# Attention probabilities turned by a product with a scaled diagonal that GpSimd makes, in a two-layer fp32 kernel

**Profiler page.** The page is one execution under the profiler, slowest core; times in us unless marked ns, Lnnn a source line. Parts: engine busy times, 40 slices in busy tenths (PEclk is TensorE's granted clock), DMA queues, the critical chain, the costliest instruction groups (busy, mean ns, idle before and its releaser), DMA issues.

```text
span 1727.5 us, 22490 instructions
## 1 busy us (share of the span) xinstructions
PE 1672.4 (97%) x7980; PEld 1370.3 (79%) x7980; DVE 695.5 (40%) x1149; ACT 628.5 (36%) x930; POOL 657.4 (38%) x282
## 2 busy tenths in 40 slices
PE   7999999999999999999999997899999999999997
PEld 6888888888886668888888886678888788887886
DVE  5333330225326755333331104946648341462232
ACT  5222331334235653333322214343533433344432
POOL 3444444443331014444444443333323224443444
PEclk9999999999999999999999996999999999999999
DMA  4322222243221002222322221222222112323222
GB/s 165 104 95 94 95 96 97 98 158 98 74 86 38 2 11 94 91 97 97 97 97 97 94 96 43 79 68 73 75 71 73 61 61 86 122 98 97 89 96 95
DMA packets 41954, 149.25 MB, mean 86 GB/s; under 512 B 4784, under 2 KB 4912, under 8 KB 41648
## 3 DMA queue, kind: packets, MB, share of 16 engines
q1 hardware_dynamic: 40112, 142.36, 24.6%
q10 hardware_dynamic: 1792, 6.19, 1.1%
HBM read 145.39 MB, written 2.10 MB: 85 GB/s over the span
## 4 chain that ended last, share of the span: by engine, by line
PE 71%; issue 20%; POOL 4%; DVE 3%; ACT 1%; DMA 0%; POOLq 0%; DVEq 0%; SPq 0%
PE ps L503 16%; PE ps L505 16%; PE ps L504 16%; PE ps L605 5%; PE ps L607 5%; PE ps L606 5%; POOL w_lo L449 4%; PE ps L762 1%; PE ps L776 1%; PE ps L786 1%; PE ps L1097 1%; PE ps L1095 1%; PE ps L524 1%; PE ps L1096 1%; PE ps L531 1%
## 5 line engine op out<-in xcount | busy, mean ns | idle before, releaser
L449 POOL TENSOR_TENSOR w_lo<-w_raw,w_hi 128x1024 fp32r<-128x1024 f32 x262 | 636.2, 2428 | 943.5 <-ACT w_hi L1131 934.7
L1131 ACT ACTIVATE w_hi<-w_raw 128x1024 fp32r<-128x1024 f32 x260 | 275.5, 1060 | 926.7 <-PE ps L505 712.9
L503 PE MATMUL ps<-h_hi,w_hi 128*128 128x512 f32 x1496 | 594.1, 397 | 10.7 <-POOL w_lo L449 6.5
L505 PE MATMUL ps<-h_hi,w_lo 128*128 128x512 f32 x1496 | 586.4, 392 | 0.0
L504 PE MATMUL ps<-h_lo,w_hi 128*128 128x512 f32 x1496 | 586.2, 392 | 0.0
L503 PEld LDWEIGHTS ps<-h_hi,w_hi 128*128 128x128 f32 x1496 | 283.3, 189 | 72.8 <-issue 9.0
L505 PEld LDWEIGHTS ps<-h_hi,w_lo 128*128 128x128 f32 x1496 | 283.1, 189 | 60.4
L504 PEld LDWEIGHTS ps<-h_lo,w_hi 128*128 128x128 f32 x1496 | 283.6, 190 | 58.0
L605 PE MATMUL ps<-hid_hi,w_hi 128*128 (+1 forms) x352 | 137.0, 389 | 0.0
L607 PE MATMUL ps<-hid_hi,w_lo 128*128 (+1 forms) x352 | 136.9, 389 | 0.0
L606 PE MATMUL ps<-hid_lo,w_hi 128*128 (+1 forms) x352 | 136.9, 389 | 0.0
(11 more groups left out here) (305 smaller groups left out, 1648.0 us busy)
## 6 DMA issues: line engine op xcount, KB each, us to landing
w_raw<-in_units SPq DMA_DIRECT2D x262, 512.0 KB, 3.3
x<-in_x SPq DMA_DIRECT2D x4, 512.0 KB, 6.4
w<-in_w ACTq DMA_DIRECT2D x1, 2048.0 KB, 7.7
out<-scr SPq DMA_DIRECT2D x8, 256.0 KB, 2.0
scr<-proj ACTq DMA_DIRECT2D x8, 128.0 KB, 3.0
inv_count<-in_inv_count ACTq DMA_DIRECT2D x1, 1024.0 KB, 4.9
const<-in_const SPq DMA_DIRECT2D x1, 770.0 KB, 9.9
q_sc<-in_row_const ACTq DMA_DIRECT2D x1, 512.0 KB, 3.6
```

Source lines behind the costliest of these rows:

```text
L449: nc.gpsimd.tensor_tensor(w_lo[:, slot, :], w_raw[:, slot, :], w_hi[:, slot, :].bitcast(F32), ALU.subtract).then_inc(w_lo_done, 1)
L503: nc.tensor.matmul(ps[:, bank, :], whi, hi[:, k, :], start=(n == 0), stop=False)
L505: mm = nc.tensor.matmul(ps[:, bank, :], wlo, hi[:, k, :], start=False, stop=(n == DC - 1))
L1131: nc.scalar.activation(w_hi[:, slot, :], w_raw[:, slot, :], ACT.Copy).then_inc(w_hi_done, 1)
```

**Old kernel.**

| | before |
|---|---|
| median of 3 runs | 1731.07 us |
| the profiled execution: time, span | 1729.24 us, 1727.5 us |
| busy share PE / DVE / ACT / POOL | 97% / 40% / 36% / 38% |
| attention, 532 to 634 us: slices 13 to 15 of 40 | PE at 9 tenths, POOL at 1, 0 and 1 |

**Task.**

```python
s = jnp.einsum('bqgrd,bkgd->bgrqk', qs, kw)
s = s - slopes[:, :, None, None] * dist_w            # causal mask where dist_w < 0
p_w = jax.nn.softmax(s, axis=-1)
o_win = jnp.einsum('bgrqk,bkgd->bqgrd', p_w, vw)
...
o = gb[..., 0:1] * o_cmp + gb[..., 1:2] * o_slc + gb[..., 2:3] * o_win
```

**Modification.** Four edits. VectorE no longer scales the probabilities; it makes the reciprocal alone. GpSimd makes for each pair and group a 128x128 diagonal, identity times reciprocal times gate, and TensorE turns the unscaled exponentials by a product with it in place of a transposition. The scores and the row maximum of pair 0 come one unit earlier in the projections (and its exponential, and head 0's bias), and the compressed branch's turns one unit later. The spread of the linear attention's root, and what follows it, start at pair 28 instead of 27, so that heads 2 and 3 are copied after the last pair.

```diff
+        diag = scr[:, 2 * RING, :].rearrange("p (n q) -> p n q", n=2 * NG)
...
+            def diagonals(m):
+                j, b, qt = PAIRS[m]
+                pool.wait_ge(rl_done, m + 1)
+                if m >= 2:
+                    pool.wait_ge(turn_ready, 2 * m - 2)
+                for g in range(NG):
+                    h = j + HPG * g
+                    nc.gpsimd.tensor_scalar(diag[:, 2 * (m % 2) + g, :], ident, psum_l[:, 2 * (m % RING) + g:2 * (m % RING) + g + 1],
+                                            gate_tok[:, qt, 3 * h + b + 1:3 * h + b + 2], ALU.mult, ALU.mult
+                                            ).then_inc(diag_done, 1)
             tails(U_FFN1, U_MIXOUT + 2)
+            for m in range(NPAIR):
+                diagonals(m)
             for h in range(GH):
                 pool.wait_ge(go_hi, h + 1)
...
-                    elif u == 16:
+                    elif u == 17:
                         turn_compressed(0)
-                    elif u == 18:
+                    elif u == 19:
                         turn_compressed(4)
                     elif u == 20:
+                        pe.wait_ge(kst_copied, 2)
+                        scores(0)
                         pe.wait_ge(pct_done[1], NH // 2)
                         turn_linear_values(0)
                     elif u == 21:
-                        pe.wait_ge(kst_copied, 2)
-                        scores(0)
                         scores(1)
...
-                        pe.wait_ge(prob_done, 2 * m + g + 1)
+                        pe.wait_ge(diag_done, 2 * m + g + 1)
...
-                            mm = nc.tensor.transpose(ps[:, 2 + g, at], prob[:, 2 * (m % RING) + g, at], ident)
+                            mm = nc.tensor.matmul(ps[:, 2 + g, at], prob[:, 2 * (m % RING) + g, at],
+                                                  diag[:, 2 * (m % 2) + g, :], start=True, stop=True)
...
-                    elif 27 <= m < 27 + GH:
-                        linear_spread(m - 27)
+                    elif m >= 28:
+                        linear_spread(m - 28)
...
-                    if m >= 29:
-                        linear_head(m - 29)
+                    if m >= 30:
+                        linear_head(m - 30)
                 load_root()
-                linear_head(GH - 1)
+                for h in range(2, GH):
+                    linear_head(h)
                 head_of(HPG - 1)
...
+                biases(0)
+                negative(0)
                 take(21, 22)
...
                 def finish(m):
...
                     nc.vector.reciprocal(psum_l[:, r:r + 2], psum_l[:, r:r + 2]).then_inc(rl_done, 1)
-                    dve.wait_ge(rl_done, m + 1)
-                    for g in range(NG):
-                        h = j + HPG * g
-                        nc.vector.tensor_scalar(prob[:, r + g, 0:w], prob[:, r + g, 0:w], psum_l[:, r + g:r + g + 1],
-                                                gate_tok[:, qt, 3 * h + b + 1:3 * h + b + 2], ALU.mult, ALU.mult
-                                                ).then_inc(prob_done, 1)
...
-                    elif 27 <= m < 27 + GH:
-                        linear_out(m - 27)
-
-                biases(0)
-                negative(0)
+                    elif m >= 28:
+                        linear_out(m - 28)
+
                 negative(1)
```

More of the change, by code:

```diff
@@ L292, in build @@
         kvc_done = sem("kvc_done")
-        cexp_ready, cexp_done, cprob_done = sem("cexp_ready"), sem("cexp_done"), sem("cprob_done")
+        cexp_ready, cexp_done, cdiag_done = sem("cexp_ready"), sem("cexp_done"), sem("cdiag_done")
         pct_done = [sem("pct_done_even"), sem("pct_done_odd")]
@@ L296, in build @@
         score_ready, neg_done, exp_done = sem("score_ready"), sem("neg_done"), sem("exp_done")
-        prob_done, turn_ready, prob_t_done = sem("prob_done"), sem("turn_ready"), sem("prob_t_done")
+        diag_done, turn_ready, prob_t_done = sem("diag_done"), sem("turn_ready"), sem("prob_t_done")
         pv_done, oc_done = sem("pv_done"), sem("oc_done")
@@ L737, in turn_compressed @@
             def turn_compressed(first):
-                pe.wait_ge(cprob_done, 1)
+                pe.wait_ge(cdiag_done, 1)
                 pe.wait_ge(tok_done, 2)
@@ L1267, in project @@
                         load_exponential()
+                        exponent(0)
                     elif u == 21:
-                        for m in range(2):
-                            exponent(m)
-                            linear_values(m)
+                        linear_values(0)
+                        exponent(1)
+                        linear_values(1)
             def linear_values(h):
@@ L1761, in beside_projections @@
                 chain.link(nc.vector.tensor_tensor(c_score, c_score, valid, ALU.mult))
-                nc.vector.tensor_tensor(sc3, sc3, rep_(c_sum[:, :]), ALU.mult).then_inc(cprob_done, 1)
+                nc.vector.tensor_tensor(sc3, sc3, rep_(c_sum[:, :]), ALU.mult).then_inc(cdiag_done, 1)
                 take(15, 17)
@@ L1768, in beside_projections @@
                     nc.vector.tensor_copy(pc_t[:, h, :], ps[0:NCMP, 4 + h % 4, :]).then_inc(pct_done[0], 1)
+                biases(0)
+                negative(0)
                 take(21, 22)
-            def attention():
-                def biases(j):
-                    for g in range(NG):
-                        h = j + HPG * g
[L1776 to L1790, removed]
@@ new lines, in biases, with negative @@
+            def biases(j):
+                if j:
+                    dve.wait_ge(neg_done, 2 * PER_J * j)
+                for g in range(NG):
+                    h = j + HPG * g
+                    ins = nc.vector.tensor_scalar(bias[:, g, :], c_("dist"), c_("slope")[:, h:h + 1], None, ALU.mult)
+                ins.then_inc(bias_done, 1)
+                dve.wait_ge(bias_done, j + 1)
+            def negative(m):
+                j, b, qt = PAIRS[m]
+                w = (qt + 1) * P
+                for g in range(NG):
+                    r = 2 * (m % RING) + g
+                    dve.wait_ge(score_ready, 2 * m + g + 1)
+                    if m >= RING:
+                        dve.wait_ge(turn_ready, 2 * (m - RING) + g + 1)
+                    nc.vector.tensor_tensor_reduce(prob[:, r, 0:w], ps[:, g, 0:w], bias[:, g, T - w:T],
+                                                   -1.0, 3.0e38, ALU.add, ALU.min, nmax[:, r:r + 1]
+                                                   ).then_inc(neg_done, 1)
@@ L1792, in finish @@
+            def attention():
                 def finish(m):
-                    j, b, qt = PAIRS[m]
-                    w, r = (qt + 1) * P, 2 * (m % RING)
+                    r = 2 * (m % RING)
                     dve.wait_ge(exp_done, 2 * m + 2)
                     nc.vector.reciprocal(psum_l[:, r:r + 2], psum_l[:, r:r + 2]).then_inc(rl_done, 1)
-                    dve.wait_ge(rl_done, m + 1)
-                    for g in range(NG):
-                        h = j + HPG * g
-                        nc.vector.tensor_scalar(prob[:, r + g, 0:w], prob[:, r + g, 0:w], psum_l[:, r + g:r + g + 1],
-                                                gate_tok[:, qt, 3 * h + b + 1:3 * h + b + 2], ALU.mult, ALU.mult
-                                                ).then_inc(prob_done, 1)
```

**Outcome.** Run time went up by 0.98%.

The changed kernel takes 1745.44 us (median of 4 runs, 1742.49 to 1747.55), the kernel before 1728.64 us beside it. The ratio is 1.0098 with a 95% interval of 1.0083 to 1.0114: about 17 us slower. The profiled execution took 1742.49 us, the fastest of the four, and its span is 13.2 us longer than before.

What follows compares the result with a forecast made beforehand. The prediction took TensorE to bound the attention over 32 pairs, with VectorE only a little less loaded. Its terms, 19 - 9 - 3 - 3 - 1 + 1 + 2, summed to +6 us, 1737 us, range 1725 to 1750.

Steps and rivals of the forecast that it cites:

- VectorE's relief and moved places, no diagonals: Attention and its borders: less waiting before turns (9 us) and scores (3), root's spread (3), earlier first scores (1); end adds 1.
- GpSimd's diagonals, made but not used: Attention: the two hand-overs VectorE to GpSimd to TensorE add 2 us; a diagonal, 0.35 to 0.5 us, fits beside other work.
- products with them: TensorE in the attention: true fp32 products replace 160 transpositions, each 0.118 us dearer, adding 19 us on the path.
- what VectorE's relief returns: Attention: without scaling, only TensorE's waiting returns, 8.8 us before the turns and an estimated 3 us before the scores.
- the spread of the linear attention's root one pair later: At 617 us: removes a 1.97 us wait and perhaps low clock worth up to 1.7 us; 3 us counted for both.
- the earlier first scores: Start of the attention: placing the first scores earlier gives about 1 us.
- the end costs 1 us: End of the attention: GpSimd's four subtractions stand behind the last diagonals, two heads behind the table load, adding 1 us.
- TensorE's busy rows were mostly latency: Rival, attention: busy rows are really latency between dependent steps; added passes fill it, waits all go, about 1724 us.
- a slow diagonal of 1 us or more: Rival, GpSimd in the attention: turns would wait for such a diagonal, making the kernel clearly slower, near 1750 us.

**Why the direction was right and the size wrong.**

The kernel became 17 us slower (1745.44 against 1728.64 us, ratio 1.0098), because every transposition of probabilities became an fp32 product, which leaves two records of 0.119 us on TensorE where a transposition leaves one, in a stretch where TensorE had next to no idle time to put them in. In the profiled executions the attention grew by 15.2 us: by 18 us of work on TensorE at the full clock (an estimate from its busy time and granted clock), less 1 us of idle time and 2 us of low clock. With the transposition put back and all else of the change kept, the kernel took 1729.85 us, ratio 1.0011: the products account for 15.0 of the 17 us. With the products alone put into the kernel before it took 1741.55 us, ratio 1.0081, 14.0 us. The forecast was +6 us. Going from the kernel before to the changed one in three steps, each a run, and setting the forecast's terms beside them (each measured step is good to about 3 us):

| step | forecast | measured |
|---|---|---|
| VectorE's relief and moved places, no diagonals | -15 | -7.1 (ratio 0.9959) |
| GpSimd's diagonals, made but not used | +2 | +9.0 (to 1.0011) |
| products with them | +19 | +15.0 (to 1.0098) |
| sum | +6 | +17 |

So two terms of the forecast failed, by about as much: what VectorE's relief returns was put 8 us too high with the moved places, and GpSimd's part 7 us too low. The products cost 4 us less than forecast, which hid a part of both.

**That a product costs 0.237 us against 0.12 us, 160 times, so 19 us on the path: right, though not all of it reached the time.** The price per call was exact: a turn of eight products left 16 records in 2.05 us, and TensorE's work in the attention grew by about 18 us. Of that 14 to 15 us reached the time. With the products alone in the kernel before, 4.0 us of it went into idle time that was there (6.8 us before, 2.8 us with them), and the profiled execution had no low clock where the one before had lost about 3 us to it. The Trainium skill, Perfetto Trace Analysis, section Transposes, says to use a transpose for a logical transposition and not a standard matmul, as it skips arithmetic; the trace agrees that the transposition is the cheaper one, with 160 records against 320 and 0.12 against 0.237 us a call.

**That VectorE's relief takes away 8.8 us of waiting before the turns and 3 us before the scores: this is the first step that failed.** Without the scaling and with nothing in its place the kernel before became only 3.1 us faster (1724.92 us, ratio 0.9982). The 8.8 us was a sum over two rows of one engine, 6.6 us on TensorE's weight loads (ten waits) and 2.2 us on its matmuls (four), which see part of the same gaps; and a weight load stands idle also while the matmuls before it still stream. The matmuls had 6.8 us of idle time in the attention for all causes together, and 4.9 us without the scaling. VectorE gave up 62 scalings, 28 us of busy time, between 532 and 634 us. But the forecast called it only a little less loaded than TensorE, where VectorE was busy for 72% of that time and TensorE's matmuls for 93%.

**That the spread of the linear attention's root one pair later takes away its wait of 1.97 us and perhaps the low clock behind it, 3 us: wrong.** With the moved places alone the time was 0.9995 of that before, and TensorE waited 2.57 us before pair 27's turn instead of 1.97 us before the spread. VectorE still took the root's reciprocal at pair 26, so its wait of 3.1 us for ScalarE's table load and the root held back pair 27's own reciprocal behind it. The consumer was moved, and the blocking instruction was not.

**That the way from VectorE over GpSimd to TensorE costs 2 us, since a diagonal takes 0.35 to 0.5 us and GpSimd is idle: right in the price of a diagonal, and the second step that failed.** A diagonal took 0.45 us in the median, and in most pairs it was ready in time. But GpSimd made the first one behind the last weight unit that it splits, and TensorE waited 2.29 us. With the diagonals made but not used, the kernel took 9.0 us more than without them (1.0011 against 0.9959). In the profiled executions of these two the attention differs by 8.2 us: 3.0 us are idle time of TensorE, and 5.2 us are longer busy time for the same 865 records, at a granted clock of 0.95 against 1.00. So less than half of it is waiting. That the waits brought the low clock is not shown: it was at the lower level for 6.4 us soon after the wait of 2.29 us in the kernel with transposition, and stayed at the upper one after the same wait in the changed kernel.

With two things moved in the changed kernel, the first diagonals ahead of that weight unit and the root's reciprocal behind pair 27's, it took 1737.47 us, ratio 1.0044 against 1.0098: 9.3 us, within 4.5 to 14. In the two profiled executions the same shows as 5.7 us. The Trainium skill, TensorE: Matmul & The Clock Gate, section "Architectural detail: the array is 16× 32×32, not 1× 128×128", calls the queues of VectorE and ScalarE strict first-in-first-out, and GpSimd's so for each of its cores. The trace agrees, with 2.29 us behind GpSimd's split and 3.21 us in which VectorE stood before the root's reciprocal with pair 27's own queued behind it.

**That the earlier first scores give 1 us and the end costs 1 us: the first too small, the second right.** In the kernel before TensorE waited 1.46 us and 1.49 us in the projections, once for VectorE's copies of the compressed branch's turned probabilities and once for the row maximum of pair 0; both waits are gone in all five kernels with the moved places. Their gain in time was not measured by itself: with the moved places alone the kernel was 0.9 us faster, within noise. At the end the first tiles of the output projection took 3.92 us instead of 2.86 us to the first attention output, since two heads now stand behind the table load.

**The two rivals named.** That TensorE's busy rows were mostly latency, so that the added work would fill it, is refuted by the run with the products alone, which cost 14.0 us; only 4 us were filled. That a slow diagonal of 1 us or more would hold the turns did not arise.

**What to carry to other kernels.**

Where TensorE's matmuls are busy for 93% or more of a stretch, a fusion that takes work from VectorE and doubles the records of its transpositions can lose, as here: price the added work in full (15 of 19 us arrived), and the relief by a run without the relieved work, not by the waits in the profile (3 us against 12). Do not add the waits of the weight loads to those of the matmuls. The stretch less the matmuls' busy time, here 6.8 us, bounds what any shorter wait can return there. Before comparing two traces, set their granted clocks side by side: between two kernels with the same records on TensorE it made 5 us. When a consumer is placed later to hide a latency, the instruction that waits for it must move as well, since all that is queued behind it on its engine waits too.

**What the runs showed of the hardware.**

TensorE's granted clock fell to the lower level, 1.2 GHz, behind the wait for the root in some executions: it was 0.51 over 3.3 us in the kernel before with the places moved, behind a gap of 2.57 us, and 0.50 with transposition in the changed kernel, behind 2.54 us. It stayed at 1.00 behind gaps of 1.99 us (no diagonals) and 1.30 us (products in the kernel before). Behind the first turn's gap of 2.29 us it was 1.00 up to 541 us in the changed kernel, but 0.50 from 534.8 to 541.2 us in the changed kernel with transposition. And it fell without a long gap: in the kernel before it was 0.52 from 587 to 590.5 us, where the last waits of the matmuls had been 0.17 and 0.31 us. So the length of the gap alone does not tell in these runs whether the clock falls. What it costs: a turn of eight transpositions took 1.97 us at the lower level and 1.09 us at the upper.

VectorE and GpSimd slow each other. In the changed kernel the two bias products of VectorE took 2.64 us while GpSimd split a weight unit. Beside two diagonals they took 0.86 us, as long as with GpSimd idle (0.88 us in the kernel before), but the diagonals took 1.34 instead of 0.88 us. Timeline of the changed kernel:

```profile
517.18 2.57 POOL L450 TENSOR_TENSOR w_lo<-w_raw,w_hi 128x1024 fp32r<-128x1024 f32 x1 [4.83 <-ACT w_hi L1147]
...
517.79 2.64 DVE L1796 TENSOR_SCALAR bias<-const 128x512 f32<-128x512 f32 x2
...
547.88 0.88 POOL L486 TENSOR_SCALAR scr<-const,psum_l,gate_tok 128x128 f32<-128x128 f32 x2 [3.18 <-DVE psum_l L1817]
...
551.47 0.86 DVE L1796 TENSOR_SCALAR bias<-const 128x512 f32<-128x512 f32 x2
...
551.65 1.34 POOL L486 TENSOR_SCALAR scr<-const,psum_l,gate_tok 128x128 f32<-128x128 f32 x2 [2.90 <-DVE psum_l L1817]
```
